# Residual additions after the branch norms: from VectorE to GpSimd

## The edit

VectorE's loop after a branch keeps only the eight multiplications. GpSimd makes the eight additions, each behind the signal of its multiplication, at a fixed place of its own instruction order: after the first norm of a layer's branches behind the split of the gate weights, after the second behind the split of the first unit of the second FFN, after the third behind the split of the first unit of the next layer, and at the end of the kernel after the last.

```diff
+                    def residual(s, sig):
+
+                        if s == 1:
+                            pool.wait_ge(sig.reloaded, 16)
+                        for k in range(KT):
+                            pool.wait_ge(sig.y_norm, KT * s + k + 1)
+                            nc.gpsimd.tensor_tensor(xT[:, k, :], xT[:, k, :], yT[:, k, :], ALU.add)\
+                                .then_inc(sig.x_ready, 1)
+
                     for s in (0, 2):
                         for grp in range(2):
                             n = U_FFN[s] + grp * GRP_U
                             for u in range(2):
                                 split(n + u, SLOT_W)
+                                if grp == 0 and u == 0 and s:
+                                    residual(1, sig)
+                                elif grp == 0 and u == 0 and l:
+                                    residual(2, signals[l - 1])
...
                         if s == 0:
                             split(U_GATES, KT * 96)
+                            residual(0, sig)
                             for q in range(15):
                                 split(U_C + q, SLOT_W)
...
+                residual(2, signals[DEPTH - 1])
...
                         dve.wait_ge(sig.rstd_ready, 2 * s + 2)
-                        for k in range(KT + 1):
-                            if k < KT:
-                                dve.wait_ge(sig.y_scaled, KT * s + k + 1)
-                                V.tensor_tensor(yT[:, k, :], yT[:, k, :], rstd[:, :], ALU.mult).then_inc(sig.y_norm, 1)
-                            if k:
-                                dve.wait_ge(sig.y_norm, KT * s + k)
-                                V.tensor_tensor(xT[:, k - 1, :], xT[:, k - 1, :], yT[:, k - 1, :], ALU.add)\
-                                    .then_inc(sig.x_ready, 1)
+                        for k in range(KT):
+                            dve.wait_ge(sig.y_scaled, KT * s + k + 1)
+                            V.tensor_tensor(yT[:, k, :], yT[:, k, :], rstd[:, :], ALU.mult).then_inc(sig.y_norm, 1)
```

## What the kernel has to compute

```python
def half_ffn(x, j, s):
    h = modulate(rmsnorm(x, g[2 * s]), mod[:, 3 * s], mod[:, 3 * s + 1])
    y = swiglu(h, p['ffn_w1'][l, j], p['ffn_w3'][l, j], p['ffn_w2'][l, j])
    return x + 0.5 * mod[:, 3 * s + 2][:, None] * rmsnorm(y, g[2 * s + 1])

x = half_ffn(x, 0, 0)
h = modulate(rmsnorm(x, g[2]), mod[:, 3], mod[:, 4])
y, new = token_mixing(h, p, l, ctx)
x = x + mod[:, 5][:, None] * rmsnorm(y, g[3])
x = half_ffn(x, 1, 2)
```

## Baseline

| what | us |
|---|---|
| median of 3 runs (3125.15 to 3128.53) | 3125.93 |
| the profiled execution | 3126.94 |
| span of its trace | 3125.2 |
| TensorE matmul busy (PE) | 2872.0 |
| VectorE busy (DVE) | 1372.8 |
| GpSimd busy (POOL) | 1530.3 |
| ScalarE busy (ACT) | 577.0 |

### One profiled run, no edit

One profiled execution on the slowest core, in us unless ns is written; L12 is line 12 of the kernel. 1 busy time (PEld: TensorE's weight loads), 2 busy tenths in 40 slices (PEclk: granted clock), 3 DMA queues, 4 the chain that ended last, 5 costly groups with the idle time before them and its releaser, 6 DMA issues.

```text
span 3125.2 us, 48646 instructions
## 1 busy us (share of the span) xinstructions
PE 2872.0 (92%) x19812; PEld 2768.6 (89%) x19812; DVE 1372.8 (44%) x1998; ACT 577.0 (18%) x972; POOL 1530.3 (49%) x1556
## 2 busy tenths in 40 slices
PE   6999999798888799999989999989988897999996
PEld 3999999698888699999979999978887886999996
DVE  4663562724556566311166526534446455110212
ACT  2110011312213521001131000122222144100111
POOL 2766765433323366555547567544233133555553
PEclk8999999899899899999989999999998998999998
DMA  7343333211102224321223423322111120212211
GB/s 276 114 142 127 121 133 113 81 58 45 46 28 95 80 88 145 117 81 60 83 66 135 135 100 136 139 90 91 47 45 45 48 89 27 81 60 85 78 60 62
DMA packets 55586, 285.25 MB, mean 91 GB/s; under 512 B 6112, under 2 KB 11872, under 8 KB 37024
## 3 DMA queue, kind: packets, MB, share of 16 engines
q1 hardware_dynamic: 48240, 262.84, 24.3%
q10 hardware_dynamic: 7216, 20.60, 1.8%
HBM read 273.45 MB, written 9.97 MB: 91 GB/s over the span
## 4 chain that ended last, share of the span: by engine, by line
PE 61%; DVE 19%; DMA 9%; issue 6%; ACT 3%; DVEq 1%; POOL 0%; SPq 0%; ACTq 0%
PE ps L559 18%; PE ps L560 17%; PE ps L561 17%; DVE const L1352 9%; DMA arena<-in_w_cols 9%; DVE hidden L1431 2%; PE ps L762 2%; DVE arena L1416 1%; PE ps L725 1%; PE ps L705 1%; DVE rstd L1428 1%; ACT arena L977 1%; DVE xT L1419 1%; ACT hidden L977 1%; PE ps L745 1%
## 5 line engine op out<-in xcount | busy, mean ns | idle before, releaser
L512 POOL TENSOR_SCALAR wsplit<-raw 128x512 fp32r<-128x512 f32 (+2 forms) x776 | 490.3, 659 | 1554.9 <-issue 810.2
L559 PE MATMUL ps<-h,wsplit 128*128 128x320 f32 (+1 forms) x3488 | 1095.5, 314 | 40.8 <-DVE h L1399 30.3
L560 PE MATMUL ps<-h,wsplit 128*128 128x320 f32 (+1 forms) x3488 | 1086.3, 311 | 0.0
L561 PE MATMUL ps<-h,wsplit 128*128 128x320 f32 (+1 forms) x3488 | 1085.8, 311 | 0.0
L517 POOL TENSOR_TENSOR wsplit<-raw,wsplit 128x512 fp32r<-128x512 f32 (+2 forms) x776 | 1046.8, 1380 | 0.0
L559 PEld LDWEIGHTS ps<-h,wsplit 128*128 128x128 f32 (+1 forms) x3488 | 662.0, 190 | 53.7 <-issue 27.4
L560 PEld LDWEIGHTS ps<-h,wsplit 128*128 128x128 f32 (+1 forms) x3488 | 662.1, 190 | 0.0
L561 PEld LDWEIGHTS ps<-h,wsplit 128*128 128x128 f32 (+1 forms) x3488 | 661.5, 190 | 0.0
L1352 DVE SCALAR_TENSOR_TENSOR const<-arena,const 128x1024 bf16<-128x1024 f32 x240 | 386.6, 1611 | 260.0 <-DMA arena<-in_w_cols 246.0
L559 PE MATMUL ps<-hidden,wsplit 128*128 128x320 f32 x1408 | 442.8, 314 | 29.2 <-DVE hidden L1431 24.4
L560 PE MATMUL ps<-hidden,wsplit 128*128 128x320 f32 x1408 | 441.3, 313 | 0.0
(11 more groups left out here) (174 smaller groups left out, 2472.9 us busy)
## 6 DMA issues: line engine op xcount, KB each, us to landing
raw<-in_w SPq DMA_DIRECT2D x88, 1024.0 KB, 5.1
arena<-in_w_cols SPq DMA_DIRECT2D x120, 512.0 KB, 3.6
raw<-in_w SPq DMA_DIRECT2D x64, 704.0 KB, 4.2
raw<-in_w_in SPq DMA_DIRECT2D x30, 1024.0 KB, 4.8
first_raw<-in_w_mod SPq DMA_DIRECT2D x12, 1024.0 KB, 5.1
raw<-in_w_out SPq DMA_DIRECT2D x8, 768.0 KB, 4.3
spill<-xT ACTq DMA_DIRECT2D x2, 2560.0 KB, 8.9
xT<-spill ACTq DMA_DIRECT2D x2, 2560.0 KB, 10.2
```

The costliest lines, as they stand in the source:

```text
L512: nc.gpsimd.tensor_scalar(w[:, 0, at], src[:, at], 1.0, 1.0, ALU.mult, ALU.mult)\
L559: mm(out, w[0], x[0], start=first, stop=False)
L560: mm(out, w[0], x[1], start=False, stop=False)
L561: return mm(out, w[1], x[0], start=False, stop=last)
```

## Expected

Between branches the slower of VectorE and GpSimd was to set the pace: 24 us lost at six norms plus 5 us from the displaced split, sum +29 us; predicted 3154 us, between 3136 and 3170.

## On the chip

New time over old: 1.0117, so slower.

The changed kernel took 3164.09 us in the median (3158.22 to 3165.48), the kernel before 3126.12 us beside it: a ratio of 1.0117, with a 95% interval of 1.0099 to 1.0134. It is slower by some 38 us. The profiled execution took 3165.48 us, its span is 3163.7 us.

The account below looks back on a forecast made before the run.

Parts of the forecast that it names:

- the additions stay on the path: Norm behind a branch: the next squares still wait for GpSimd's additions, so the slower engine of the two sets the pace.
- VectorE's free time is worth nothing: Behind the multiplications: VectorE has nothing else to do with the time set free, as it waits for `rstd` next.
- an addition beside the multiplications at 2.0 us: Norm: GpSimd's 640-column addition, about 1.55 us by the slope, taken as 2.0 us until VectorE is through, through mutual disturbance.
- the norm at 17 us: Eight multiplications and additions behind a branch: 17 us in all, against 13 us before.
- The loss was put at 4 us at each norm: Norms behind a branch: 4 us lost at each of six, 24 us.
- The weight split that the additions push back: Next inputs that VectorE makes: the displaced GpSimd split costs some 1 us more at five norms, 5 us.
- The way to end not slower: Engines hardly disturb each other, an addition takes 1.5 us: about 3129 us; chances within 0.2% 0.09, faster 0.03.

## Afterwards

### Why the prediction was right in direction and range, and where its sum was short

The main cause: while GpSimd adds the finished tiles to x, VectorE's multiplication of two SBUF tensors and that addition take turns. At each of the six norms behind a branch the time from the first multiplication to the last addition rose from between 11.85 and 13.0 us to 16.9, 27.2 us in all of the 38. Beside each other a multiplication lasts 2.15 us and an addition 2.11, where alone they last 0.81 and 1.53. ScalarE gets a finished tile every 2.08 us; VectorE, doing both operations itself, gave one every 1.47. With the reciprocal root written to PSUM and one input of the multiplication read from there instead of SBUF, and nothing else altered, both engines ran at their own speed (0.81 and 1.54 us), the norm fell from 16.9 to 12.9 us, and the kernel from 1.0117 of the kernel before to 1.0034 (3164 to 3134 us). The same edit to the kernel before left it at 0.9993, within its interval of no change.

The Trainium skill states in "SBUF — State Buffer", section "Who interferes with whom", that a VectorE instruction with two SBUF inputs contends with a GpSimd instruction that reads SBUF, while one with at most one SBUF input, outside the 2-port modes, doesn't. The traces agree with both (2.15 us with two inputs in SBUF, 0.81 with one in PSUM). In its section "SBUF: two separate sides" that page of the Trainium skill states that whichever of the two starts first holds the shared ports for the whole instruction, and the other is blocked. The additions nearly agree: back to back a tile costs 0.74 us of VectorE and 1.50 of GpSimd, 2.24 together, and it took 2.08. The inputs of one run did not: there a VectorE instruction that had begun stayed held up while two later GpSimd instructions ran at full speed (at the end of this section).

Point by point:

- The prediction said that the additions stay on the path, and that VectorE's free time is worth nothing: right. ScalarE's squares waited for GpSimd's tiles, and behind its multiplications VectorE idled 6.8 us for the next `rstd`.
- It put an addition beside the multiplications at 2.0 us, and so the norm at 17 us: right in mechanism and close in size (2.11 and 16.9). The loss was put at 4 us at each norm, 24 in all; it was 3.9 to 5.1, 27.2 in all. The prediction took the 13.0 us of the first norm as the time before for all six, but three of them had no weight split of GpSimd's under the first multiplications and stood at 11.85.
- The weight split that the additions push back into VectorE's making of the next branch's inputs was put at "some 1 us more at five of the norms, 5 us", with no working shown: the mechanism was right, and the size was the step that failed. It cost 2.43 us at each of the five, 12.1 us; with that split put back in front of the additions, the stretch was back at its old 15.38 us and the kernel took 3152.8 us. The inputs are made by instructions with two large SBUF inputs, which wait for the split as the multiplication waits for the additions: with one of the two in PSUM, the first four instructions on them took 1.92 us again, from 4.61, beside the same split.
- So the sum was +29 us (which makes 3155, where 3154 was written) against 38 measured: 3 us too little at the norms and 7 too little at the inputs, less 1 us on which it said nothing. That last is the wait from the last addition to the inputs, 1.7 us shorter, and the rest of the span, 0.9 us longer; the rest differs by more than that between other traces, so that it came out so small is luck.
- The way to end not slower, that the engines hardly disturb each other: it was priced at 3129 us, 3 more than before. The engines did disturb each other, and so it didn't come about. With the multiplication freed of the conflict the kernel took 3133.7 us beside 3123.5 of the kernel before, with the first step of the inputs freed as well 3128.7, both still slower than before (intervals of 1.0016 to 1.0051 and 1.0010 to 1.0030). Even with the conflict at the multiplication gone, a tile came every 1.50 us from GpSimd, against 1.47 from VectorE doing both: no gain on this path.

Not tried: freeing VectorE's second step on the inputs, which adds into `h` and keeps two SBUF inputs; with the first step freed the inputs' stretch stayed 0.9 us longer than before the change, and that step, the first time, took 1 us more. With the multiplication alone reading PSUM that stretch was 18.5 us at four norms of five, and 17.8 at the fifth and in the changed kernel. At those four VectorE's first instruction on the inputs, 0.34 us when alone, lasted some 3.45 us, until three of the four two-input instructions of GpSimd's split were through, and these kept their 1.25 to 1.29 us; at the fifth the engines alternated. What decides this stays open: the start alone doesn't, as in both cases VectorE began 0.40 to 0.42 us behind the second of those four. Open too is why the kernel with the multiplication freed was some 6 us quicker than its stretches add up to.

### What to carry to other kernels

Before work goes from VectorE to GpSimd to run side by side, look at the inputs of both. Two SBUF tensors on VectorE beside GpSimd's additions, and beside its splits, gave turns here, so add the two durations and don't take the larger. With one input in PSUM the two did overlap, and then the question is only whether GpSimd's own time per tile is below what it replaces. And follow what the inserted work pushes back in GpSimd's order: it comes to lie beside other VectorE instructions, here a stretch that sets the pace, and that was a third of the loss (12.1 us of 38).

### What the runs showed of the hardware that was not expected

- Overlap under the conflict brought 0.16 us of 2.24 a tile: next to nothing, where some sharing had been reckoned with.
- Turns need not alternate. One VectorE instruction that takes 0.34 us alone lasted 3.45 us, while two GpSimd instructions that began after it ran undisturbed (1.29 us each).
- The conflict hits the instruction, not the stage: with the first step of the inputs reading PSUM, that step was at full speed (1.92 us for four pieces, beside a GpSimd split of weights) and the very next instruction with two SBUF inputs took 1.98 us for two pieces instead of 1.00.
- VectorE's multiplication costs 0.81 us whether its second input lies in SBUF or in PSUM (128x640 fp32), and ScalarE writes the root in 0.71 us to PSUM and 0.74 to SBUF, so here the way round the conflict has no price in time of its own.
